# Differential attention: separate rings for its two maps, biases one unit further ahead, long and short query tiles in turn, all weight copies on ScalarE

**Profile.** The page is one execution under the profiler, slowest core; times in us unless marked ns, Lnnn a source line. Parts: engine busy times, 40 slices in busy tenths (PEclk is TensorE's granted clock), DMA queues, the critical chain, the costliest instruction groups (busy, mean ns, idle before and its releaser), DMA issues. The chain is left out here.

```text
span 2756.5 us, 34569 instructions
## 1 busy us (share of the span) xinstructions
PE 2555.9 (93%) x12876; PEld 2103.1 (76%) x12876; DVE 1392.9 (51%) x3016; ACT 1029.7 (37%) x2375; POOL 183.7 (7%) x188
## 2 busy tenths in 40 slices
PE   8999978999987699988989999886999999999998
PEld 6887877788866588876668887665778888888877
DVE  5244258447678754148846631587572232223235
ACT  4223116446665433138732241444352122122132
POOL 2000000000000103002200011341000000000000
PEclk9999989869999899999999999898999999999999
DMA  4112220000000243100021142002430111111113
GB/s 150 34 46 71 68 64 1 1 1 1 2 1 1 103 148 78 31 6 22 24 66 50 50 168 80 1 1 80 157 138 31 58 46 50 48 49 47 50 59 140
DMA packets 105077, 153.04 MB, mean 56 GB/s; under 512 B 35408, under 2 KB 49872, under 8 KB 104912
## 3 DMA queue, kind: packets, MB, share of 16 engines
q1 hardware_dynamic: 96464, 125.67, 14.7%
q0 software_dynamic: 3840, 12.59, 1.1%
q10 hardware_dynamic: 4608, 12.58, 1.1%
HBM read 121.44 MB, written 29.36 MB: 55 GB/s over the span
## 5 line engine op out<-in xcount | busy, mean ns | idle before, releaser
L202 PE MATMUL banks<-mhT,mmwhi 128*128 128x512 f32 x1024 | 316.1, 390 | 3.9 <-ACT qsq L3123 2.8
L193 PE MATMUL banks<-mmwhi,fT 128*128 128x512 f32 x1024 | 315.9, 390 | 3.8 <-ACT qsq L3123 3.8
L193 PE MATMUL banks<-g1whi,hT 128*128 128x512 f32 (+1 forms) x1024 | 303.4, 380 | 8.2 <-ACT gates L428 2.9
L177 DVE TENSOR_TENSOR mmwlo<-mmwraw,mmwhi 128x512 fp32r<-128x512 f32 x144 | 97.3, 690 | 368.5 <-ACT mmwhi L172 368.4
L172 ACT ACTIVATE mmwhi<-mmwraw 128x512 fp32r<-128x512 f32 x144 | 89.3, 629 | 411.9 <-DMA mmwraw<-in_w_down 207.0
L193 PEld LDWEIGHTS banks<-mmwhi,fT 128*128 128x128 f32 x1024 | 191.8, 188 | 45.3 <-ACT qsq L3123 5.5
L202 PEld LDWEIGHTS banks<-mhT,mmwhi 128*128 128x128 f32 x1024 | 191.5, 188 | 45.4 <-ACT qsq L3123 4.1
L193 PEld LDWEIGHTS banks<-g1whi,hT 128*128 128x128 f32 x1024 | 188.3, 189 | 45.6 <-issue 4.3
L202 PE MATMUL banks<-mhT,mmwlo 128*128 128x512 f32 x512 | 199.3, 389 | 0.0
L193 PE MATMUL banks<-mmwlo,fT 128*128 128x512 f32 x512 | 199.2, 389 | 0.0
L193 PE MATMUL banks<-g1wlo,hT 128*128 128x512 f32 (+1 forms) x512 | 193.7, 378 | 0.0
(11 more groups left out here) (427 smaller groups left out, 5137.6 us busy)
## 6 DMA issues: line engine op xcount, KB each, us to landing
mmwraw<-in_w_up SPq DMA_DIRECT2D x64, 256.0 KB, 2.7
mmwraw<-in_w_down SPq DMA_DIRECT2D x64, 256.0 KB, 2.6
g1wraw<-in_w_in SPq DMA_DIRECT2D x56, 256.0 KB, 2.7
g3wraw<-in_w_in SPq DMA_DIRECT2D x40, 256.0 KB, 2.6
qx<-x_scratch SPq DMA_DIRECT2D x16, 512.0 KB, 6.5
xt<-in_x SPq DMA_DIRECT2D x8, 512.0 KB, 5.3
z_scratch<-zst POOLq DMA_DIRECT2D x16, 256.0 KB, 4.0
cw<-in_cmp_w SPq DMA_DIRECT2D x2, 2048.0 KB, 9.9
```

What stands on the lines that cost most here:

```text
L177: self.nc.vector.tensor_tensor(self.lo[n][:, c], self.raw[n][:, c], f32(self.hi[n][:, c]), ALU.subtract)\
L193: ins = self.nc.tensor.matmul(out, l, r[:, c], start=k == 0 and i == 0, stop=k == self.nk[j] - 1 and i == 2)
L202: ins = self.nc.tensor.matmul(out, l[:, col], r, start=k == 0 and i == 0, stop=k == self.nk[j] - 1 and i == 2)
```

**Timings so far.**

- time, median of 3: 2760.41 us (2760.18 to 2764.68)
- the profiled execution's own time: 2758.24 us
- its span in the profile: 2756.5 us
- granted TensorE clock, mean of the span: 0.962
- busy over the span: TensorE, VectorE, ScalarE: 2555.9, 1392.9, 1029.7 us
- the differential attention in the span: from about 812 to 934 us

**Computes.**

```python
# 4 heads x 2 maps, 64 dimensions a map, values of 128 columns a head
s = jnp.einsum('bhcqd,bhckd->bhcqk', qb, k).astype(jnp.float32) * scale
dist = (qpos[:, None] - kpos[None, :]).astype(jnp.float32)
s = s - slopes[None, :, None, None, None] * dist
s = jnp.where(dist >= 0, s, -jnp.inf)
p = jax.nn.softmax(s, axis=-1)
p = p[:, :, 0] - lam * p[:, :, 1]
return jnp.einsum('bhqk,bhkd->bhqd', p.astype(v.dtype), v)
```

**Patch.** The generic `attention_stage` gives way to a `diff_stage` of its own. The order of the units, the place of the score tiles, the distance between the steps and the engine of the copies differ; the arithmetic of a unit is the same.

```diff
-    for t in range(NT):
-        for h in range(DIFF_HEADS):
-            units.append(Unit(t, ...
+    for a, b in ((4, 3), (5, 2), (6, 1), (7, 0)):
+        for h in range(H):
+            units += [(a, h), (b, h)]
...
-    XR = slots
-    x = [mem.at(f"{name}x", x_kb + width / 256 * i, [P, width], F32) for i in range(XR)]
+    AR, BR = 4, 3
+    xa = [mem.at("dxa", kb, [P, SEQ], F32) for kb in x_kb[0:AR]]
+    xb = [mem.at("dxb", kb, [P, SEQ], F32) for kb in x_kb[AR:AR + BR]]
...
 TensorE
-            for s in issue[0]:
-                scores(s)
-            for u in range(len(units)):
-                for s in issue[u + 1]:
-                    scores(s)
-                transposes(u)
-                if u >= lag:
-                    values(u - lag)
+            for u in range(3):
+                scores(u)
+            for u in range(NU):
+                if u + 3 < NU:
+                    scores(u + 3)
+                transposes(u)
+                if u >= 1:
+                    values(u - 1)
+            values(NU - 1)
...
 ScalarE
-            for u in range(len(units)):
-                for s in issue[u] if ahead > 2 else range(u * maps, (u + 1) * maps):
-                    ... exponential of s
-                if u >= 1:
-                    for c in chunk_range(u - 1):
-                        if c % 2 == 0:
-                            evacuate(act, c, copy, aev)
+            exp(0)
+            exp(1)
+            for u in range(NU):
+                if u >= 1:
+                    copies(u - 1)
+                if u + 2 < NU:
+                    exp(u + 2)
+            copies(NU - 1)
...
 VectorE
-            for s in issue[0]:
-                bias_max(s)
-            for u in range(len(units)):
-                if u >= 1:
-                    for c in chunk_range(u - 1):
-                        if c % 2 == 1:
-                            evacuate(dve, c, nc.vector.tensor_copy, dev)
-                if maps == 2:
-                    weights(u)
-                for s in issue[u + 1]:
-                    bias_max(s)
-                if u > lag:
-                    output(u - lag - 1)
+            bias_min(0)
+            bias_min(1)
+            for u in range(NU):
+                if u + 2 < NU:
+                    bias_min(u + 2)
+                weights(u)
+                if u >= 2:
+                    output(u - 2)
+            output(NU - 2)
+            output(NU - 1)
```

More of the change, by code:

```diff
@@ L950, in _ @@
             last.then_inc(tk, 1)
[L954 to L964, removed]
@@ L967, in attention_stage @@
-def attention_stage(nc, sem, name, mem, C, units, maps, psum2, psum, x_kb, pt_kb, stat_kb, store=None,
-                    width=SEQ, slots=4, ahead=2, lag=1):
-    XR = slots
-    x = [mem.at(f"{name}x", x_kb + width / 256 * i, [P, width], F32) for i in range(XR)]
[L974 to L1069, removed]
-            for s in issue[0]:
-                scores(s)
-            for u in range(len(units)):
-                for s in issue[u + 1]:
-                    scores(s)
-                transposes(u)
-                if u >= lag:
-                    values(u - lag)
[L1079 to L1085, removed]
-            for u in range(len(units)):
-                for s in issue[u] if ahead > 2 else range(u * maps, (u + 1) * maps):
[L1089 to L1093, removed]
-                if u >= 1:
-                    for c in chunk_range(u - 1):
-                        if c % 2 == 0:
-                            evacuate(act, c, copy, aev)
[L1098 to L1121, removed]
-                if maps == 2:
-                    ch.link(nc.vector.scalar_tensor_tensor(out=st[:, 5, b:b + 1], in0=st[:, 2, a:a + 1],
-                                                           scalar=C["nlam"][:], in1=st[:, 3, b:b + 1], op0=ALU.mult,
-                                                           op1=ALU.mult))
-                    nc.vector.scalar_tensor_tensor(out=x[a % XR][:, 0:un.n], in0=x[b % XR][:, 0:un.n],
-                                                   scalar=st[:, 5, b:b + 1], in1=x[a % XR][:, 0:un.n], op0=ALU.mult,
-                                                   op1=ALU.add).then_inc(p_ready, 1)
-                elif un.coef is not None:
-                    ch.link(nc.vector.tensor_tensor(st[:, 3, a:a + 1], st[:, 3, a:a + 1], un.coef, ALU.mult))
-            def output(u):
-                un = units[u]
-                a = (u * maps) % 16
-                dve.wait_ge(o_ready, u + 1)
-                if un.out_free:
-                    un.out_free(dve)
-                ps = psum[6 + u % 2][:, un.out_col:un.out_col + un.out.shape[1]]
-                if un.add:
-                    nc.vector.scalar_tensor_tensor(out=un.out, in0=ps, scalar=st[:, 3, a:a + 1], in1=un.out,
-                                                   op0=ALU.mult, op1=ALU.add).then_inc(o_done, 1)
-                else:
-                    nc.vector.tensor_scalar(un.out, ps, st[:, 3, a:a + 1], None, ALU.mult).then_inc(o_done, 1)
-            for s in issue[0]:
-                bias_max(s)
-            for u in range(len(units)):
-                if u >= 1:
-                    for c in chunk_range(u - 1):
-                        if c % 2 == 1:
-                            evacuate(dve, c, nc.vector.tensor_copy, dev)
-                if maps == 2:
-                    weights(u)
-                for s in issue[u + 1]:
-                    bias_max(s)
-                if u > lag:
-                    if maps == 1:
-                        weights(u - lag - 1)
-                    output(u - lag - 1)
-            for c in chunk_range(len(units) - 1):
-                if c % 2 == 1:
-                    evacuate(dve, c, nc.vector.tensor_copy, dev)
-            for u in range(len(units) - lag - 1, len(units)):
-                if maps == 1:
-                    weights(u)
-                output(u)
@@ L1532, in _, with diff_stage, keys, place_x @@
             output(NU - 1)
+def diff_stage(nc, sem, mem, C, qT, k_hi, k_lo, dv, o_diff, psum2, psum, x_kb, pt_kb, stat_kb, old):
+    H = DIFF_HEADS
+    units = []
+    for a, b in ((4, 3), (5, 2), (6, 1), (7, 0)):
+        for h in range(H):
+            units += [(a, h), (b, h)]
+    NU = len(units)
+    AR, BR = 4, 3
+    xa = [mem.at("dxa", kb, [P, SEQ], F32) for kb in x_kb[0:AR]]
+    xb = [mem.at("dxb", kb, [P, SEQ], F32) for kb in x_kb[AR:AR + BR]]
+    pt = [mem.at("dpt", pt_kb + 2 * i, [P, 4, P], F32) for i in range(4)]
+    st = mem.at("dst", stat_kb, [P, 4, 16], F32)
+    s_ready, m_ready, e_ready, p_ready = sem("di_s"), sem("di_m"), sem("di_e"), sem("di_p")
+    t_ready, copied, o_ready, o_done, chain = sem("di_t"), sem("di_copied"), sem("di_o"), sem("di_od"), sem("di_chain")
+    def keys(u):
+        return (units[u][0] + 1) * P
+    def place_x(s):
+        u, i = divmod(s, 2)
+        return xb[u % BR] if i else xa[u % AR]
+    chunks, of_unit = [], []
+    for u in range(NU):
+        mine = [(u, c, min(4, units[u][0] + 1 - c)) for c in range(0, units[u][0] + 1, 4)]
+        of_unit.append(range(len(chunks), len(chunks) + len(mine)))
+        chunks += mine
+    bank, freed, user, b = [], [], {}, 0
+    for s in range(2 * NU):
+        two = keys(s // 2) > 512
+        b += b % 2 if two else 0
+        mine = [b % 4, b % 4 + 1] if two else [b % 4]
+        freed.append(max(user.get(m, -1) for m in mine))
+        bank.append(b % 4)
+        user.update((m, s) for m in mine)
+        b += len(mine)
+    def score_bank(s, c, n):
+        return psum2[bank[s] // 2][:, (bank[s] % 2) * 512 + c:(bank[s] % 2) * 512 + c + n]
+    with nc.Block() as block:
+        @block.sync
+        def _(sp):
+            for s in old:
+                sp.sem_clear(s)
+        @block.tensor
+        def _(pe):
+            def scores(u):
+                t, h = units[u]
+                for s in (2 * u, 2 * u + 1):
+                    m = 2 * h + s % 2
+                    if freed[s] >= 0:
+                        pe.wait_ge(m_ready, freed[s] + 1)
+                    for c in range(0, keys(u), 512):
+                        n = min(512, keys(u) - c)
+                        nc.tensor.matmul(score_bank(s, c, n), qT[:, m, tile(t)], k_hi[:, m, c:c + n], start=True, stop=False)
+                        last = nc.tensor.matmul(score_bank(s, c, n), qT[:, m, tile(t)], k_lo[:, m, c:c + n], start=False,
+                                                stop=True)
+                    last.then_inc(s_ready, 1)
+            def transposes(u):
+                pe.wait_ge(p_ready, u + 1)
+                for c in of_unit[u]:
+                    _, k, n = chunks[c]
+                    if c >= 2:
+                        pe.wait_ge(copied, c - 1)
+                    for i in range(n):
+                        last = nc.tensor.transpose(psum[4 + c % 2][:, tile(i)], xa[u % AR][:, tile(k + i)], C["ident"][:])
+                    last.then_inc(t_ready, 1)
+            def values(u):
```

(84 more changed lines are left out.)

**Forecast.** VectorE was taken to bound the stage: a 92 us floor plus 4, 6 and 2 us gave 104 us, 18 less than 122.0. That put the kernel at 2742 us, 8 times in 10 between 2735 and 2751.

**Outcome.** The kernel now needs 0.96% less time.

The kernel takes 2733.42 us (median of 5 runs, 2725.28 to 2741.35) against 2760.41 us before (5 runs, 2757.31 to 2764.68): a ratio of 0.9904, 95% interval 0.9876 to 0.9931.

A forecast was written before the change was run, and what follows sets the result against it.

The forecast's parts named there:

- VectorE sets the pace: In the 122.0 us stage between two barriers, VectorE was claimed the busiest engine, 100.27 us, falling to an estimated 89.
- its wait for the exponential goes: VectorE's wait before combining for the unit's second exponential, 15.6 us over 31 units, was to go.
- ScalarE rises to about 74 us: In the stage, ScalarE takes VectorE's 24 copies and rises from 62.53 to about 74 us, below the other engines.
- The 11.6 us of copies: VectorE's 24 copies of transposed weights in the stage, median 483 ns, go to ScalarE, taking 11.6 us from VectorE.
- The losses set against these gains: Time coming back in the stage: 4 us for uneven pairs, 6 us for filling and draining, 2 us for the clock.
- filling and draining the deeper loop: At the stage's two ends, filling and draining three units' depth was to cost 6 us.
- the low clock: The stage's start falls in a stretch with mean granted clock 0.72, now with longer tiles, costing 2 us more.
- 92 us of VectorE's work with its small dependent steps: Floor for the stage: VectorE's work of 89 us, with the combining's dependent small steps 92 us.
- 4 us for the pairs of eight and one tiles: In these pairs VectorE finishes the short unit before TensorE has made the next scores, given 4 us.
- The prediction's way to the slower side: Most of the stage at TensorE's lower clock: its work near 165 us, kernel about 2803; slower by over 0.2%, chance 0.04.

**Why the prediction was right in its cause and wrong in its size.**

The main cause of the 24.0 us that the stage got shorter (122.65 to 98.65 us) is the greater distance: TensorE makes the scores three units ahead of the combining in place of one, and VectorE the biases two units ahead in place of one. With that distance (and the score buffers it needs) as the only change the stage fell to 105.79 us, and the program's median from 2759.38 to 2743.93 us. With everything but the distance the stage rose to 130.36 us and the median to 2768.98 (at a mean clock of 0.91 in the stage, whose share was not taken apart). The distance takes away VectorE's wait for the second exponential, 15.6 us before and none after. A further 8 to 9.5 us is the copies that went to ScalarE (106.85 to 98.65 us with long and short units in turn, 105.79 to 96.30 us with the units in the old order), but only on top of the distance: moved alone, they changed nothing (124.05 us, the wait rising from 15.6 to 24.9 us). In steps the stage goes from 122.65 us to 105.79 with the distance, to 96.30 with the copies, and to 98.65 with the new order of units; each is one trace, and the last step is not shown to be clear of their spread.

TensorE's low clock near the start of the stage before is not that cause. Windows rows of the kernel before, the first 20 us of the stage and the rest of it:

```profile
811.65:831.65 20.00, 14.10 (x72) 11.97 (x72) 14.64 (x70) 10.05 (x40) 0.00 (x0) 0.74 0.01 2
831.65:934.30 102.65, 79.50 (x552) 68.93 (x552) 85.65 (x210) 52.48 (x112) 0.00 (x0) 1.00 0.00 1
```

Of VectorE's 22.4 idle us 17.0 lie in the second row, at a granted clock of 1.00. How much of the other 5.4 us is the clock's is not shown.

Point by point:

- That VectorE sets the pace and that its wait for the exponential goes was right. VectorE was said to need 89 us; it was busy for 89.06.
- That ScalarE rises to about 74 us and stays below the others was right in kind; it rose to 70.43.
- The 11.6 us of copies and the 15.6 us of waiting were taken as two gains that add up. For this change, which makes both, the sum stands; with the copies moved alone the stage did not get shorter (124.05 us), so the first term is worth nothing without the second.
- The losses set against these gains were too large, and this is the step that failed: filling and draining the deeper loop and the low clock above all. The prediction had 92 us of VectorE's work with its small dependent steps, 4 us for the pairs of eight and one tiles, 6 us for filling and draining and 2 us for the clock, 104 us in all; the last two had no row behind their size. The trace has 98.65. The first is 91.3 us (89.06 busy and two rows of 1.1 us in front of the small steps). The waits for scores inside the loop are about 3.4 us (2.1 in front of the units of eight tiles, 1.0 in front of those of seven, the rest near the start). The two ends are about 3.2 us (0.94 us from the first matmul to the first bias, 1.96 us of waiting for the last products, 0.27 us behind the last output), and two earlier waits for products 0.5 us. The clock took nothing: it stood at 1.00.
- The low clock was read as belonging to that place in the program, and it did not come again there. Below, the 8 us from 812 us on, near the start of the stage, in the kernel before and in the new one.

The windows view of the kernel before:

```profile
812.00:816.00 4.00, 1.54 (x12) 1.21 (x11) 2.28 (x14) 1.92 (x9) 0.00 (x0) 0.84 0.03 8
816.00:820.00 4.00, 3.40 (x14) 2.92 (x14) 2.95 (x18) 1.92 (x9) 0.00 (x0) 0.50 0.00 0
```

The same of the new kernel:

```profile
812.00:816.00 4.00, 3.43 (x18) 2.74 (x17) 3.67 (x11) 3.34 (x9) 0.00 (x0) 1.00 0.02 6
816.00:820.00 4.00, 2.86 (x17) 2.08 (x15) 3.86 (x12) 2.95 (x9) 0.00 (x0) 1.00 0.00 0
```

  Before, TensorE was busy for 1.54 of 4 us with units of one tile, and the clock fell to 0.50, its lower level of 1.2 GHz. The new stage begins with units of five and four tiles and three units of scores, and the clock stays at 1.00. But the low clock does not simply go with the old units either. With the distance as the only change, and so with the same short units first, it stayed at 1.00 over the whole stage; its first 8 us:

```profile
817.56:821.56 4.00, 2.94 (x23) 2.63 (x24) 3.38 (x23) 3.19 (x17) 0.00 (x0) 1.00 0.04 8
821.56:825.56 4.00, 2.78 (x21) 2.30 (x20) 3.86 (x22) 2.88 (x12) 0.00 (x0) 1.00 0.01 2
```

  With the new order of units and the old distance it fell to 0.50 all the same; from 4 to 12 us into that stage:

```profile
817.36:821.36 4.00, 2.63 (x13) 2.18 (x13) 2.92 (x8) 2.16 (x6) 0.00 (x0) 0.80 0.00 0
821.36:825.36 4.00, 3.63 (x16) 3.53 (x17) 2.88 (x8) 2.21 (x5) 0.00 (x0) 0.50 0.00 0
```

  What makes it fall stays open. The prediction's way to the slower side, a stage mostly at the low clock, did not come about. Its 165 us for TensorE's work there came without a working; 93.28 us scaled by the granted clocks of 0.96 and 0.50 would be about 179 us, an estimate.
- The range ended at 2735 us and the median is 2733.42. The forecast was 2760.41 us less 18, 9.0 us above the median that was measured. Of these the losses are 5.35 us (104 less 98.65). Some 0.65 us are the stage's length before, 122.65 us where 122.0 was taken; 0.8 us are the earlier start of the stage in the trace after; and 2.2 us come from the profiled execution of before, which was that much faster than its kernel's median. So with the losses at their measured size the forecast would have been about 2737 us, inside the stated range, and the last 1.6 us beyond it lie well inside the runs' spread, 2725.28 to 2741.35 us for the new kernel. In the profiled executions of before, after and the five experiments the stage began anywhere from 809.61 to 817.56 us, behind code that is the same in all.

The timeline of VectorE in the new kernel, one pair of a short and a long unit (start us, us, the idle time before it in brackets), shows the loss that was foreseen:

```profile
889.14 0.16 DVE L1466 RECIPROCAL dst<-dst 128x2 f32<-128x2 f32 x1
889.33 0.22 DVE L1467 SCALAR_TENSOR_TENSOR dst<-dst,nlam 128x1 f32<-128x1 f32 x1
889.59 0.35 DVE L1469 SCALAR_TENSOR_TENSOR dxa<-dxb,dst,dxa 128x128 f32<-128x128 f32 x1
890.18 0.35 DVE L1476 TENSOR_SCALAR o_diff<-banks,dst 128x128 f32<-128x128 f32 x1 [0.24 <-PE banks L1404]
891.10 1.23 DVE L1458 CUSTOM_DVE_ANT_0 dxa<-banks,dist 128x1024 f32<-128x1024 f32 x1 [0.57 <-PE banks L1382]
```

VectorE is through with the unit of one tile by 890.5 us and waits 0.57 us for the scores of the next unit of eight. Such waits are the price of taking long and short units in turn; with the old order and the rest of the change kept, VectorE waited for scores at the start alone (0.8 us), and the stage took 96.30 us.

The Trainium skill, page "Perfetto Trace Analysis", section "Optimization Strategy", says that where the most-contended engine changes over time, interleaving the regimes may improve performance. Here no gain is seen: 98.65 us with long and short units in turn against 96.30 us in the old order, where VectorE was already busy for 3.86 of 4.00 us among short units and for 11.75 of 12.00 among long ones. The same page, section "Optimizing Scalar/DVE Operations", says that with VectorE saturated it may make sense to offload work to ScalarE. The runs agree where VectorE had no wait for ScalarE left (106.85 to 98.65 us), and moving the copies gave nothing where it had one (122.65 to 124.05 us).

**What to carry to other kernels.**

An engine that sets the pace and still waits has two things to lose, its work and its wait. Work taken from it while the wait is a chain through another engine only turns into more wait, so open the chain first (start the next unit's head before this unit's tail) and then take work away. Do not carry a low granted clock over from one trace into a sum for another kernel: here it was gone at the same place in the new kernel, and it came and went with either order of the units. Ask rather what the engine that sets the pace loses while the clock is low. And give the filling and draining of a deeper loop a size from rows: here the two ends took 3.2 us and not 6.

**What the runs showed of the hardware.**

A copy of transposed weights from PSUM to SBUF took ScalarE somewhat less time than VectorE: one of 128 x 512 took ScalarE 596 ns on average in the new kernel and VectorE 683 ns in the kernel before. So the move added no work to speak of: ScalarE's busy time in the stage rose by 7.9 us (62.53 to 70.43) while VectorE's fell by 11.2. The Trainium skill, page "VectorE: DVE Perf Modes", section "The TRN2 errata — SBUF-src ops pay a fixed extra latency per instruction", gives cycles for such copies from which I estimate 570 ns for ScalarE and 658 ns for VectorE; the traces agree within 5%.

TensorE's clock can fall with next to no loss, where another engine sets the pace. With the old order of units on the new stage it stood at 0.85 and 0.73 in the first two stretches of about 4 us, and VectorE was busy for 3.58 of 4.20 and 3.79 of 4.00 us there all the same. With scores and biases only one unit ahead again the clock averaged 0.91 over the stage; how much of those 130.36 us is the clock's was not taken apart.
